# More buffers for x, residual rows and logarithms, with redrawn orders, in an eight-core encoder block

## The edit

The kernel gets a third 4 KB buffer for blocks of x in stage A (the block is asked for three blocks ahead, and block 6 already in the setup, behind a wait for the fourth piece of the first weights), a fourth 4 KB buffer for residual rows in stage B (the last block's own buffer goes), and a third buffer for logarithms. The area for the descriptors of software transfers goes from 8192 to 2048 bytes, and U grows from 76 to 80 KB. All four order tables are replaced by others; they merge the same streams. The tables are left out below.

```diff
--- before.py
+++ after.py
@@ -31,58 +31,57 @@
 
 
 PE_ORDER = unpacked(
...
 ACT_ORDER = unpacked(
...
 DVE_ORDER = unpacked(
...
 SP_ORDER = unpacked(
...
 BY_VECTOR = ()
 
 
 def build_nc(S):
     NB = S // 128
     NT = S // 512
-    nc = bass.Bass("TRN2", target_bir_lowering=False, dynamic_dma_scratch_size=8192)
+    nc = bass.Bass("TRN2", target_bir_lowering=False, dynamic_dma_scratch_size=2048)
 
     def din(name, shape):
         return nc.dram_tensor(name, list(shape), F32, kind="ExternalInput").ap()
@@ -118,7 +117,7 @@
     NRING = 36
     SLOT0 = 16
     NX = 3
-    NL = 2
+    NL = 3
     NDV = 6
     cstb = sb("cstb", NCST, BF16)
     gf = sb("gfs", D, F32)
@@ -137,7 +136,7 @@
     dvr = sb("dvr", NDV * 512, F16).rearrange("p (s f) -> p s f", f=128)
     qb = [sb("q%d" % i, 512, BF16) for i in range(4)]
     zab = [sb("za%d" % i, 512, BF16) for i in range(4)]
-    UBYTES = 76 * KB
+    UBYTES = 80 * KB
     U = sb("U", UBYTES // 4, F32)
 
     def uview(off, nbytes, dt):
@@ -163,7 +162,7 @@
 
 
     W1 = uview(0, 32 * KB, BF16).rearrange("p (j c n) -> p j c n", j=8, c=8)
-    xb1 = [uview(32 * KB + 4 * KB * i, 4 * KB, F32) for i in range(2)]
+    xb1 = [uview(o * KB, 4 * KB, F32) for o in (32, 36, 76)]
     sq1 = [uview(52 * KB + 2 * KB * i, 2 * KB, BF16) for i in range(4)]
     hb1 = [uview(40 * KB + 2 * KB * i, 2 * KB, BF16) for i in range(2)]
     hT1 = [uview(44 * KB + 8 * KB * i, 8 * KB, BF16).rearrange("p (c t) -> p c t", c=8) for i in range(2)]
@@ -184,13 +183,12 @@
     dump = [uview(4 * KB + 2 * KB * i, 2 * KB, BF16) for i in range(2)]
     mT3 = uview(24 * KB, 8 * KB, BF16).rearrange("p (c t) -> p c t", c=8)
     xv = [uview(24 * KB + KB * i, KB, F16) for i in range(4)]
-    xr = [uview((40, 52, 66)[i] * KB, 4 * KB, F32) for i in range(3)]
+    xr = [uview(o * KB, 4 * KB, F32) for o in (40, 52, 66, 76)]
     zz = [uview(56 * KB + KB * i, KB, BF16) for i in range(2)]
     zzs = [uview(56 * KB + KB * i, KB, F16) for i in range(2)]
     sga = [uview(58 * KB + KB * i, KB, F16) for i in range(2)]
     sgb = [uview(60 * KB + KB * i, KB, F16) for i in range(2)]
     tm = [uview(62 * KB + KB * i, KB, F16) for i in range(4)]
-    xend = uview(32 * KB, 4 * KB, F32)
     lsq = [uview(28 * KB + 2 * KB * i, 2 * KB, F32) for i in range(2)]
     zsx = [uview(72 * KB + KB * i, KB, F16) for i in range(2)]
     ya3f = uview(70 * KB, 4 * KB, BF16)
@@ -217,7 +215,7 @@
 
     t_f, a_f, v_f = sem("t_f"), sem("a_f"), sem("v_f")
 
-    d_x0, d_x1 = sems("d_x0", 4), sems("d_x1", 2)
+    d_x0, d_x1 = sems("d_x0", 4), sems("d_x1", 3)
     a_ss, v_ts, g_rs, v_hb, a_zs = sem("a_ss"), sem("v_ts"), sem("g_rs"), sem("v_hb"), sem("a_zs")
     d_hTs, d_qs, d_zas, d_dvs, v_dv = sems("d_hTs", 2), sems("d_qs", 4), sems("d_zas", 4), sem("d_dvs"), sem("v_dv")
 
@@ -226,12 +224,12 @@
         sem("t_z"), sem("a_sig"), sem("v_pr"), sem("a_ln"), sem("t_c"), sem("a_x"), sem("v_x"), sem("t_o"), sem("v_y"))
 
     d_w = sems("d_w", 3)
-    d_hT, d_ya, d_xr, d_out = sem("d_hT"), sem("d_ya"), sems("d_xr", 3), sems("d_out", 3)
+    d_hT, d_ya, d_xr, d_out = sem("d_hT"), sem("d_ya"), sems("d_xr", 4), sems("d_out", 4)
     d_wv, a_g, v_z, v_za, a_ge, a_sz, v_gs, a_lsq, v_ln, g_vr = (
         sem("d_wv"), sem("a_g"), sem("v_z"), sem("v_za"), sem("a_ge"), sem("a_sz"), sem("v_gs"), sem("a_lsq"), sem("v_ln"),
         sem("g_vr"))
     a_za, a_sx = sem("a_za"), sem("a_sx")
-    d_xe, d_oe = sem("d_xe"), sem("d_oe")
+    d_oe = sem("d_oe")
     v_yb, v_m, v_os, a_os, g_or, v_fin = sem("v_yb"), sem("v_m"), sem("v_os"), sem("a_os"), sem("g_or"), sem("v_fin")
 
 
@@ -430,7 +428,9 @@
             yield 1
         e.dma_start(out=c32[:, 128:NCST], in_=cst_d[:, 128:NCST]).then_inc(d_cst, 16)
         yield 1
-        for blk in range(4, 6):
+        for blk in range(4, 7):
+            if blk == 6:
+                e.wait_ge(d_w1[3], 16)
             sp_x1(e, blk)
             yield 1
 
@@ -451,23 +451,23 @@
 
     def x1buf(blk):
 
-        return x0[blk] if blk < 4 else xb1[blk % 2]
+        return x0[blk] if blk < 4 else xb1[(blk - 4) % 3]
 
     def sp_x1(e, blk):
-        if blk >= 6:
-            e.wait_ge(v_hb, blk - 1)
+        if blk >= 7:
+            e.wait_ge(v_hb, blk - 2)
         e.dma_start(out=x1buf(blk), in_=x_d[blk * 128:(blk + 1) * 128, :]).then_inc(x1_landed(blk)[0], 16)
 
     def x1_landed(blk):
-        return (d_x0[blk], 16) if blk < 4 else (d_x1[blk % 2], 16 * (blk // 2 - 1))
+        return (d_x0[blk], 16) if blk < 4 else (d_x1[(blk - 4) % 3], 16 * ((blk - 4) // 3 + 1))
 
     def sp_fill(e):
         yield from sp_setup(e)
         for kind, a, m in A_ORDER:
             if kind == "hb" and a == 6:
                 yield from sp_setup2(e)
-            if kind == "hb" and 4 <= a and a + 2 < NB:
-                sp_x1(e, a + 2)
+            if kind == "hb" and 4 <= a and a + 3 < NB:
+                sp_x1(e, a + 3)
                 yield 1
             if kind == "mm" and a == NT - 1 and m == 6:
                 e.wait_ge(v_hb, NB)
@@ -534,6 +534,8 @@
                     yield 1
                     sp_xr(e, 4 * t + 2)
                     yield 1
+                    sp_xr(e, 4 * t + 3)
+                    yield 1
                 if t == NT - 1 and kind == "gb":
                     if m < 5:
                         sp_w(e, 13 * t + 6 + m, x)
@@ -562,12 +564,6 @@
                     yield 1
                     sp_hT(e, t + 1)
                     yield 1
-                if t == NT - 1 and kind == "pa" and m == 1:
-                    sp_xr(e, NB - 1)
-                    yield 1
-                if t < NT - 1 and kind == "o" and m == 3:
-                    sp_xr(e, 4 * t + 3)
-                    yield 1
                 if kind == "o" and m == 7 and t + 1 < NT:
                     sp_w(e, 13 * t + 14, x)
                     yield 1
@@ -593,20 +589,10 @@
             e.wait_ge(t_f, NO[last] + 1)
         e.dma_start(out=wp[i % 3][:, 0:n], in_=w_s[k][:, 0:n]).then_inc(d_w[i % 3], 16)
 
-    def xrow(blk):
-
-        return xend if blk == NB - 1 else xr[blk % 3]
-
-    def xrow_landed(blk):
-
-        return (d_xe, 16) if blk == NB - 1 else (d_xr[blk % 3], 16 * (blk // 3 + 1))
-
     def sp_xr(e, blk):
-        if blk == NB - 1:
-            e.wait_ge(t_f, NO["gb", NT - 1, 7] + 1)
-        elif blk >= 3:
-            e.wait_ge(d_out[blk % 3], 16 * (blk // 3))
-        e.dma_start(out=xrow(blk), in_=x_d[blk * 128:(blk + 1) * 128, :]).then_inc(xrow_landed(blk)[0], 16)
+        if blk >= 4:
+            e.wait_ge(d_out[blk % 4], 16 * (blk // 4))
+        e.dma_start(out=xr[blk % 4], in_=x_d[blk * 128:(blk + 1) * 128, :]).then_inc(d_xr[blk % 4], 16)
 
     def sp_q(e):
 
@@ -654,10 +640,10 @@
         for h in range(2):
             c = slice(h * 512, h * 512 + 512)
             e.wait_ge(v_fin, NB + h)
-            e.dma_start(out=out_d[(NB - 1) * 128:NB * 128, c], in_=xend[:, c]).then_inc(d_oe, 16)
+            e.dma_start(out=out_d[(NB - 1) * 128:NB * 128, c], in_=xr[3][:, c]).then_inc(d_oe, 16)
         e.wait_ge(d_oe, 32)
-        for i in range(3):
-            e.wait_ge(d_out[i], 16 * ((NB + 1 - i) // 3))
+        for i in range(4):
+            e.wait_ge(d_out[i], 16 * (NT if i < 3 else NT - 1))
 
 
     def pe_setup(e):
@@ -1015,7 +1001,7 @@
         emptied(e, "o", t, 2 * b + 1)
         if blk >= 2:
             e.wait_ge(a_os, blk - 1)
-        e.activation(out=dump[b % 2], in_=xrow(blk), func=AF.Square, accum_out=c_os(blk)).then_inc(a_os, 1)
+        e.activation(out=dump[b % 2], in_=xr[blk % 4], func=AF.Square, accum_out=c_os(blk)).then_inc(a_os, 1)
 
     def act_sig(e, k):
         if slot(k) == 0 and k < NRING:
@@ -1274,8 +1260,8 @@
             e.tensor_tensor(out=tm[(2 * m + h) % 4], in0=bank(*x), in1=gate(g), op=ALU.mult).then_inc(v_f, 1)
         else:
             b, hf = m // 2, m % 2
-            e.wait_ge(*xrow_landed(4 * a + b))
-            xh = xrow(4 * a + b)[:, hf * 512:(hf + 1) * 512]
+            e.wait_ge(d_xr[b], 16 * (a + 1))
+            xh = xr[b][:, hf * 512:(hf + 1) * 512]
             filled(e, *x)
             e.tensor_tensor(out=xh, in0=bank(*x), in1=xh, op=ALU.add).then_inc(v_f, 1)
 
@@ -1359,10 +1345,10 @@
         if blk == NB - 1:
             for h in range(2):
                 c = slice(h * 512, h * 512 + 512)
-                e.scalar_tensor_tensor(out=xend[:, c], in0=xend[:, c], scalar=c_or(blk), in1=gf[:, c], op0=ALU.mult,
+                e.scalar_tensor_tensor(out=xr[3][:, c], in0=xr[3][:, c], scalar=c_or(blk), in1=gf[:, c], op0=ALU.mult,
                                        op1=ALU.mult).then_inc(v_fin, 1)
         else:
-            e.scalar_tensor_tensor(out=xrow(blk), in0=xrow(blk), scalar=c_or(blk), in1=gf, op0=ALU.mult,
+            e.scalar_tensor_tensor(out=xr[blk % 4], in0=xr[blk % 4], scalar=c_or(blk), in1=gf, op0=ALU.mult,
                                    op1=ALU.mult).then_inc(v_fin, 1)
         yield 1
 
@@ -1458,7 +1444,7 @@
                 if blk == NB - 1:
```

(49 more changed lines are left out.)

## The computation

```python
h = rmsnorm(x, norm_g[l])
proj = jnp.einsum('bsd,de->bse', h, w_in[l])
q, k, v, z_a, u_b, v_b, z_b, g_a, g_b = jnp.split(proj, pts, axis=-1)
y_a = stick_breaking_attention(q, k, v) * jax.nn.silu(z_a)
y_b = spatial_gating(jax.nn.gelu(u_b), jax.nn.gelu(v_b), sgu_ln_g[l], sgu_ln_b[l],
                     w_spatial[l], b_spatial[l]) * jax.nn.silu(z_b)
p_a = jnp.einsum('bse,ed->bsd', y_a, w_up_a[l])
p_b = jnp.einsum('bse,ed->bsd', y_b, w_up_b[l])
merged = jax.nn.sigmoid(g_a) * p_a + jax.nn.sigmoid(g_b) * p_b
x = x + jnp.einsum('bsd,de->bse', merged, w_out[l])
...
# inside stick_breaking_attention, for each block of 128 queries
z = jnp.einsum('bhqd,bhkd->bhqk', qb, kb)
log_keep = jnp.where(before, jax.nn.log_sigmoid(-z), 0.0)
log_stick = lax.cumsum(log_keep, axis=3, reverse=True) - log_keep
log_w = jax.nn.log_sigmoid(z) + log_stick
w = jnp.where(before, jnp.exp(log_w), 0.0)
o = jnp.einsum('bhqk,bhkd->bhqd', w, vb)
```

## The kernel as it stood

| | before |
|---|---|
| median of three times | 1353.25 us |
| all three | 1353.25, 1511.37, 1352.88 us |
| the profiled execution's own time | 1351.01 us |
| span of its slowest core (core 6) | 1349.4 us |
| spans of the eight cores | 1336.1 to 1349.4 us |
| TensorE busy | 1286.2 us (95%) |
| VectorE busy | 1123.3 us (83%) |
| ScalarE busy | 1066.4 us (79%) |
| GpSimd busy | 149.8 us (11%) |
| transfers of x to U, issue to landing | 7.0 us median |

### Profiler output for the unedited kernel

How to read it: one execution, slowest core, us unless ns; L and a number is a source line. 1 busy time by engine, 2 the same in 40 slices (tenths; PEclk the granted TensorE clock), 3 DMA queues, 4 the chain that set the end, 5 groups by cost and what they waited for, 6 DMA issues and landing times.

```text
span 1349.4 us, 26140 instructions; the slowest of 8 cores (1336.1 to 1349.4 us)
## 1 busy us (share of the span) xinstructions
PE 1286.2 (95%) x7399; PEld 549.6 (41%) x7399; DVE 1123.3 (83%) x1539; ACT 1066.4 (79%) x1324; POOL 149.8 (11%) x152
## 2 busy tenths in 40 slices
PE   4999989998999999999999999999999999999997
PEld 2444434443443344344444444444443444343433
DVE  4468866867869888988899899899899999999976
ACT  2759988886889888988977988888788889877851
POOL 2110101111101002100200110030011002001201
PEclk9999999999999999999999999999999999999999
DMA  9888978788554357344545543653555345445563
GB/s 224 188 176 166 155 133 153 180 151 180 119 171 182 121 172 239 130 134 171 201 160 187 196 157 110 227 196 130 174 181 183 118 173 192 154 136 196 203 211 121
DMA packets 85194, 227.74 MB, mean 169 GB/s; under 512 B 9152, under 2 KB 50112, under 8 KB 77888
## 3 DMA queue, kind: packets, MB, share of 16 engines
q1 hardware_dynamic: 75696, 194.09, 45.4%
q0 software_dynamic: 9360, 31.99, 12.9%
HBM read 201.01 MB, written 52.30 MB: 188 GB/s over the span
## 4 chain that ended last, share of the span: by engine, by line
PE 74%; DMA 7%; issue 6%; DVE 6%; ACT 5%; POOL 1%; DVEq 0%; ACTq 0%; SPq 0%; POOLq 0%
PE ps L748 14%; PE lp L814 10%; PE ps L849 8%; PE ps L771 8%; PE ps L701 8%; PE ps L781 7%; PE ps L741 5%; DMA U<-x 4%; PE ps L704 4%; PE ps L735 3%; ACT ring L1030 3%; PE lp L830 2%; PE lp L820 2%; DMA U<-w 1%; DVE ring L1376 1%
## 5 line engine op out<-in xcount | busy, mean ns | idle before, releaser
L1030 ACT ACTIVATE ring<-lp 128x1024 f16<-128x1024 f32 x576 | 562.6, 1029 | 103.4 <-PE lp L814 72.2
L1376 DVE TENSOR_TENSOR ring<-ring 128x1024 f16<-128x1024 f16 x516 | 352.2, 686 | 30.3 <-DVE ring L1376 23.9
L1384 DVE TENSOR_TENSOR ring<-ring,X 128x4096 f16<-128x4096 f16 x144 | 327.1, 2284 | 13.4 <-ACT X L1046 13.3
L748 PE MATMUL ps<-U 128*128 128x512 bf16 x1024 | 244.6, 380 | 1.0 <-DVE U L1122 0.9
L814 PE MATMUL lp<-q,kT 64*128 64x512 bf16 x1152 | 212.0, 408 | 17.1 <-ACT ring L1030 12.2
L701 PE MATMUL ps<-U 128*128 128x512 bf16 x768 | 182.6, 386 | 9.9 <-DVE U L1112 5.0
L849 PE MATMUL ps<-ring,dvr 128*64 128x512 f16 x1152 | 145.9, 386 | 4.0 <-DVE za L1399 2.8
L748 PEld LDWEIGHTS ps<-U 128*128 128x128 bf16 x1024 | 92.4, 98 | 127.9 <-issue 29.2
L814 PEld LDWEIGHTS lp<-q,kT 64*128 64x128 bf16 x1152 | 74.1, 138 | 157.5 <-issue 153.1
L771 PE MATMUL ps<-U 128*128 128x512 bf16 x512 | 122.2, 380 | 0.4 <-DVE U L1293 0.2
L781 PE MATMUL ps<-U 128*128 128x512 bf16 x512 | 119.1, 380 | 0.3 <-DVE U L1346 0.3
(11 more groups left out here) (89 smaller groups left out, 1320.8 us busy)
## 6 DMA issues: line engine op xcount, KB each, us to landing
U<-w_s SPq DMA_DIRECT2D x64, 768.0 KB, 4.9
U<-w_s SPq DMA_DIRECT2D x42, 1024.0 KB, 6.3
U<-x SPq DMA_DIRECT2D x60, 512.0 KB, 7.0
dvr<-dv_s SPq DMA_DIRECT2D x144, 128.0 KB, 5.3
out<-U POOLq DMA_DIRECT2D x31, 512.0 KB, 4.0
hT_s<-U SPq DMA_DIRECT2D x8, 1024.0 KB, 11.2
U<-hT_s SPq DMA_DIRECT2D x8, 1024.0 KB, 8.1
w_s<-wr POOLq DMA_DIRECT2D x16, 384.0 KB, 13.5
```

Source lines behind the costliest of these rows:

```text
L748: ins = e.matmul(ps, lhsT=w[:, o + c * 128:o + (c + 1) * 128], rhs=hT3[:, c, :], start=(c == 0), stop=(c == 7))
L1030: e.activation(out=ring[:, slot(k), :], in_=ZP[TICK["z", k] % 2], func=AF.Sigmoid, scale=-0.125).then_inc(a_sig, 1)
L1376: e.tensor_tensor(out=ring[:, slot(k), :], in0=ring[:, slot(k - 1), :], in1=ring[:, slot(k), :], op=ALU.mult).then_inc(v_pr, 1)
L1384: e.tensor_tensor(out=ring[:, k:k + 4, :], in0=ring[:, k:k + 4, :], in1=Xb[s % NX].unsqueeze(1).to_broadcast([128, 4, 1024]), op=ALU.mult) ...
```

## Forecast, written ahead of the run

TensorE, busy 95% of the span, was taken as the bound, idling for late x in the projections; 9 us idle time, 3 us clock and 1 us other buffers sum to 13 us, giving 1340 us, range 1328 to 1353 us.

## Timing with the edit

The edit hardly moved the run time (+0.43%).

| | before | after |
|---|---|---|
| median | 1352.61 us (7 runs) | 1358.23 us (7 runs, 1355.93 to 1359.16) |
| ratio to before | | 1.0043, 95% interval 1.003 to 1.0056 |
| spans of the cores | 1336.1 to 1349.4 us | 1351.8 to 1356.7 us |

The change makes the kernel slower by 0.43%, 5.6 us by the medians. In the profiled runs the slowest core loses 7 us, but the fastest loses 16: before, the cores lay 13 us apart, now 5.

What follows compares the result with a forecast made beforehand.

Steps and rivals of the forecast that it cites:

- Late x bounds the projections, and a third buffer cures it: Projections, 100 to 400 us: TensorE idles 17.2 us behind late x; a third buffer asks for each block one block earlier.
- nearly all: ScalarE's waits for x: about 13.5 us more lead (24 blocks over some 330 us) suffices for nearly all of 29.1 us.
- 9 us of idle time and 3 us of clock: Projections, 100 to 400 us: TensorE regains 9 of 17.2 us idle, and 3 of about 5 us lost to lower clock.
- 1 us of gain for the residual and logarithm buffers: After 400 us, where TensorE idles 17.5 us in 900: fourth residual and third logarithm buffer together gain 1 us.
- The smaller descriptor area costs nothing: The 2 KB area for descriptors of software transfers was given nothing in the sum.
- The other side: Work bunches up behind the projections, or the smaller area holds back first weights: 1362 us; no separate chance given.

## Looking back

### Why the prediction was wrong

The prediction said 1340 us, with a range of 1328 to 1353 us; the kernel took 1358.2 us. The main cause is the new order tables: with the tables of before put back alone, and all the buffers kept, the kernel took 1338.0 us, and was 0.95% faster than before instead of 0.43% slower. That is 20.2 us by the medians, which were taken beside different runs of before, and 18.7 us (1.38%) by the ratios to before. By ratios the whole adds up so: the third buffer for x gains 1.52%, the other buffers and the 2 KB area lose 0.57%, the new orders lose 1.38%, in all 0.43% lost.

- **Late x bounds the projections, and a third buffer cures it: right.** With this buffer alone and the old orders (and a 4 KB area, for room) the kernel took 1333.7 us against 1354.4 us on the same chip. ScalarE's waits for x fell from 29.1 to 12.5 us, less far than the "nearly all" of the prediction, as 7.7 us of the rest is one wait at the start (330 us over 24 blocks is 13.75 us more lead, not 13.5, which changes nothing); TensorE's idle time from 100 to 400 us fell from 17.2 to 4.7 us. (The DMA engines were 67 to 85% busy in that stretch; the prediction's 88% is that of the first 100 us.)
- **Its size, 9 us of idle time and 3 us of clock: too small.** In the profiled runs the idle time gave back 12.5 us and the clock 5.0 (TensorE's busy time for the same matmuls went from 1286.2 to 1281.2 us, the granted clock from 0.994 to 0.999); by the medians it was 20.7 us in all.
- **No term for the new orders, and 1 us of gain for the residual and logarithm buffers: this is the step that failed.** The sum is 9 + 3 + 1 us, all for buffers; the four redrawn tables stand in it at nothing, without a reason. They cost 18.7 us by the ratios. The 1 us has the wrong sign too: with the residual and logarithm buffers and the 2 KB area the kernel with old orders is 0.57%, 7.7 us, slower than with the buffer for x alone. A table decides on every engine which ready step stands behind one that isn't ready. It was to be read in the new table that VectorE takes the fifth block's step before the fourth transpose's eviction, though that block of x lands last.
- **Where the cost of the orders lies.** The new orders up to the end of the projections, with the old ones behind them, cost 13.6 us over the old orders (1351.5 us); there TensorE was busy for 73.5 of the first 100 us against 81.6, and over the span for 5.3 us more with the same matmuls. One piece of it is the first projection, which waits 5.3 us for x that it doesn't need; in the whole change with these two steps of VectorE exchanged it starts 3.4 us earlier, and the kernel took 1353.5 us, 4.7 us less by the medians and 2.4 by the ratios. The new orders behind the projections, with the old ones up to there, cost 0.58%, 7.8 us: TensorE's waits for ScalarE's sigmoids from 400 to 1300 us are 14.2 us with them and 8.2 without. Which steps of the order make these waits longer was not followed.
- **The sum by stretches.** From the buffer for x alone (span of the slowest core 1330.9 us) to the whole change (core 3, 1354.4 us) are 23.5 us. TensorE's idle time grows by 13.1 us: 6.7 in the first 100 us, 2.7, 0.8 and 3.3 us in the three stretches from 400 to 1300 us, less 0.4 between 100 and 400 us. The other 10.4 us are busy time for the same matmuls (1291.65 against 1281.2 us), at a mean granted clock of 0.994 against 0.999. These two clocks make about 6 of the 10.4 us, an estimate (1281.2 us times 0.999 / 0.994, less 1281.2 us); the other 4 us stay open. That the clock falls more with the new orders is seen; that the extra idle time makes it fall was not isolated.
- **The smaller descriptor area costs nothing: not refuted, and not shown.** With 4 KB and the third buffer for x the kernel is at its fastest. With 2 KB and the other buffers it is still faster than before, but 0.57% slower than that, and which of these brings that is open. The Trainium skill (SBUF — State Buffer, on the size of SBUF) counts this area as room taken from SBUF; no run here times the area by itself.
- **The other side was named near the measured time, with another mechanism.** The prediction's rival had orders that leave room for late x which then comes in time, work that bunches up, or first weights held back by the smaller area, at 1362 us, and the range ended below it at 1353 us. The orders are the cause, but at the start by the opposite: they put a step that needs x too early. That the time came near 1362 us is in that part luck.

### What to carry to other kernels

Where each engine follows a fixed order, a change of buffers and a redrawing of the orders are two changes: time them apart, as here 13 us of gain by the buffers and 19 us of loss by the orders, by the ratios, hid in one difference of 0.4%. In a new order, look first at the start and at each step that needs a transfer: everything behind it on that engine inherits its lateness, however short the step is. Extra buffers off the path can come with a cost too (here 0.57%, with the 2 KB area); a likely way, not tried apart, is that in a shared request queue each new request moves those behind it.

### What the runs showed that was not expected

- New orders on the old buffers took 1439.5 us, 6.5% more than before, while on the new buffers they cost 1.4% over the old ones. In this kernel an order bore more buffers than it was drawn for, and not fewer: the old orders gained 1.5% with the buffer for x alone and 0.95% with all the new ones.
- The cores of one chip run the same program and differed by 13 us before; with the third buffer for x alone by 2.6 us. The spread was a sign of transfers that came late on some cores: ScalarE's waits for x up to 400 us were 12.1 to 29.1 us before, longest on the slowest core, and 11.3 to 13.3 us with that buffer. The slowest core sets the time.
- With old orders and all new buffers, all eight cores waited 1.0 to 5.4 us for the load of the attention's result in the second stage, and at most 0.7 us with the buffer for x alone. It is seen again with the new orders up to the end of the projections and the old ones behind (1.4 to 5.9 us), and on no core with the new orders behind. It may be part of the 0.57% between the two kernels; which of the other buffers it comes from was not tried apart.
